# An RWKV recurrence of 64-token chunks: from 128x128 blocks, one direction after the other, to 64x64 quadrants with both directions and the next preparation interleaved

### What does this kernel compute?

```
def rwkv7_scan(r, w, k, v, a, b, s0):
    '''S_t = S_{t-1} (diag(w_t) + a_t b_t^T) + v_t k_t^T ; y_t = S_t r_t. inputs (2, B, L, H, N).'''
    def step(s, inp):
        r_t, w_t, k_t, v_t, a_t, b_t = inp
        sa = jnp.einsum('...vk,...k->...v', s, a_t)
        s = s * w_t[..., None, :] + sa[..., :, None] * b_t[..., None, :] + v_t[..., :, None] * k_t[..., None, :]
        return s, jnp.einsum('...vk,...k->...v', s, r_t)
```

```
X  = (I - strict(a b^T))^-1               (doubling over levels 1, 2, 4, ... 32)
u  = X (strict(a k^T) v + a S)
S' = decay * (S + b^T u + k^T v)
y  = incl(r b^T) u + incl(r k^T) v + r S  (only in the second sequence)
```

### What does the change do?

- **Blocks.** Every matrix of a chunk is 64x64 and lies in the quadrant of its chunk (partitions 0 to 63 or 64 to 127). Products of one sort run over 8 heads and 2 chunks in 16 matmuls of 64 rows, 64 weight columns and 64 moving columns. `in_chunk` alternates two quadrants on the diagonal, `by_position` goes through four (`QUADS`). One VectorE or ScalarE instruction then takes all 8 heads (128x512), where four streams had one each.
- **Algebra.** The corrected values U are computed from the state directly (`correct`), instead of forming a transition matrix, a state term and a corrected receptance first.
- **Order.** Direction 0 and direction 1 are two chains (`chain_unit`), and beside them the preparation of the next step (`prep_unit`) runs with operands in double buffers. `together` asks each chain for a piece in turn, and then one of the two preparations. Chain 1 starts after two such rounds, if there are preparations. Every piece waits only for the marks that it names.
- **Preparation.** The sums of squares of the keys are computed once for all four tiles (`key_sums`). Two products per unit, and two for the bonus in the second sequence, go to GpSimd. The transposes are part of `prep_unit`.
- **Constants.** A first set (`K2A`, 2246 columns, 1123 KB) is loaded before the stage; the rest (`K2`, 3240 columns, 1620 KB) after it, behind `uT`. The reload of 256 KB goes. The eight banks are named as four pairs, so that one instruction can read two of them.

`invert` and `Stream` stay, for the gated-delta branch. The core of the diff, with what the prediction speaks of:

```diff
-ARENA = 36928
+ARENA = 40512
...
+        pair = [ctx.enter_context(nc.psum_tensor(f"pair{i}", [P, 2, 512], F32)) for i in range(4)]
+        bank = [pair[i // 2][:, i % 2, :] for i in range(8)]
...
-            load(kc2, k2)
+            load(kc2[:, 0:K2A["all"]], k2[:, 0:K2A["all"]])
...
+            def key_sums():
+                sq = key_room.rearrange("p a (h n) -> p (a h) n", n=CH)
+                link(tt(key_room, bc[:, :, 512:1024], row("k_k").unsqueeze(1).to_broadcast([P, T2, 512]), ALU.mult))
+                link(tt(sq, sq, sq, ALU.mult))
+                link(nc.vector.tensor_reduce(rsk.rearrange("p a h -> p (a h)"), sq, AX, ALU.add))
+                return nc.vector.tensor_scalar(rsk, rsk, 1.0, EPS, ALU.mult, ALU.add)
+            dve_step(key_sums)
+            act_step(lambda: nc.scalar.activation(rsk, rsk, ACT_F.Sqrt))
+            dve_step(lambda: nc.vector.reciprocal(rsk, rsk))
...
+            def pe_after(fn, *marks):
+                if PE:
+                    for who, n in marks:
+                        PE.wait_ge(done[who], n)
+                    fn().then_inc(pe_done, 1)
+                c.pe += 1
+                return "pe", c.pe
...
+            QUADS = ((0, 0), (1, 1), (0, 1), (1, 0))
...
+                def by_position(w, A, B):
                     for i in range(4):
+                        for g, c_ in QUADS:
+                            last = mm(by_head[half[c_], 4 * g + i, w, :], A[half[g], i, half[c_]], B[half[g], i, half[c_]],
+                                      start=True, stop=True)
                     return last
-                return fn
+
+                def in_chunk(o, A, B):
+                    for q in range(RH):
+                        for c_ in range(2):
+                            last = mm(o[half[c_], q, :], A[half[c_], q, :], B[half[c_], q, :], start=True, stop=True)
+                    return last
+
+                def key_products():
+                    last = by_position(0, kT, aT)
+                    return by_position(1, kT, rT) if late else last
+                p = pe_after(key_products, *ready, *before)
...
+                    tt(Mt, by_head[:, :, 0, :], mask("nstrictT"), ALU.mult)
+                    link(tt(Xt, by_head[:, :, 0, :], mask("off0T"), ALU.mult))
+                    if late:
+                        tt(rb, by_head[:, :, 1, :], mask("inclT"), ALU.mult)
+                    both = chainmem[d][:, 1:3, :, :].rearrange("p a h n -> p (a h) n")
+                    return tt(both, both, eye.unsqueeze(1).to_broadcast([P, 2 * RH, CH]), ALU.add)
+                m_turned = dve_after(turned_masks, p)
...
+                def key_values():
+                    for q in range(RH):
+                        h = head_of(q)
+                        for c_ in range(2):
+                            last = mm(full[1][half[c_], h, :], ak[half[c_], q, :], v[half[c_], h, :], start=True, stop=True)
+                    return last
+                p_av = pe_after(key_values, m_x)
+                m_av = act_after(lambda: copy_act(av, full[1]), p_av)
...
+                for level in range(1, LEVELS):
+                    p = pe_after(lambda: in_chunk(full[0], Mt, X), m_x)
+                    m_y = dve_after(lambda: tt(Y, full[0], by8(k2a(f"lv{level}{d}", CH)), ALU.mult), p)
+                    yield
+                    if level < LEVELS - 1:
+                        p = pe_after(lambda: in_chunk(full[0], Xt, Y), m_y, m_xt)
+                        m_x = act_after(lambda: copy_act(X, full[0]), p)
+                    p = pe_after(lambda: in_chunk(full[1], Y, Xt), m_y, m_xt)
+                    m_xt = act_after(lambda: copy_act(Xt, full[1]), p)
...
+                for c_ in (first, 1 - first):
+                    hc = half[c_]
+
+                    def correct(g):
+                        for i in range(4):
+                            last = mm(full[0][hc, 4 * g + i, :], Wt[half[g], c_, i, :], N0[half[g], c_, i, :],
+                                      start=False, stop=(g == 1 and i == 3))
+                        return last
+                    p = pe_after(lambda: correct(0), p, m_n0)
+                    yield
+                    p = pe_after(lambda: correct(1), p)
+                    m_u = dve_after(lambda: nc.vector.tensor_copy(U[hc, :, :], full[0][hc, :, :]), p)
+                    yield
+
+                    def move():
+                        if c_ != first:
+                            state_values(c_)
+                        for i in range(4):
+                            for g in range(2):
+                                last = mm(moved[half[g], i, :], bb[hc, 2 * i + g, :], U[hc, 4 * g + i, :],
+                                          start=False, stop=(i == 3))
+                        return last
+                    p = pe_after(move, m_u)
+
+                    def update():
+                        link(tt(st, moved, N0[:, c_, :, :], ALU.add))
+                        if c_ == first:
+                            return tt(N0[:, 1 - c_, :, :], st, dcol[:, :, 1:2].to_broadcast([P, 4, CH]), ALU.mult)
+                        return tt(st, st, dcol[:, :, 2:3].to_broadcast([P, 4, CH]), ALU.mult)
+                    m_n0 = dve_after(update, p)
...
+                def unit_keys():
+                    link(nc.gpsimd.tensor_tensor(kk, k, row("k_k"), ALU.mult))
+                    return nc.gpsimd.tensor_tensor(heads(kk), heads(kk), rsk[:, T, :].unsqueeze(2).to_broadcast([P, RH, CH]),
+                                                   ALU.mult)
+                g_kk = pool_after(unit_keys, *room)
...
+                def exps():
+                    nc.scalar.activation(ic, b0[:, :], ACT_F.Exp, scale=exp_scale)
+                    return nc.scalar.activation(dcol, b1[:, 0:12].rearrange("p (a b) -> p a b", b=3), ACT_F.Exp,
+                                                scale=-exp_scale)
+                a_en = act_after(exps, p, m_keys)
+                p = pe_after(lambda: mm(b1[:, :], k2a(f"cumx{d}"), lw, start=True, stop=True), a_en)
...
+                def scaled():
+                    tt(kd, kd, ic, ALU.mult)
+                    tt(bb, bb, ic, ALU.mult)
+                    last = nc.vector.scalar_tensor_tensor(aa, kk, -1.0, aa, ALU.mult, ALU.mult)
+                    return tt(lw, r, lw, ALU.mult) if late else last
+                m = dve_after(scaled, a_ex, m_keys, *g_bonus)
...
+                while n and (n - 1, d) not in keys_used:
+                    yield
+
+                def turned_keys():
+                    turn4(b0, bb)
+                    return turn4(b1, kd)
+                p = pe_after(turned_keys, a_at, *m_rt)
...
+            def together(chains, preps):
+
+                chains, preps = list(chains), list(preps)
+                turn_ = 0
+                while chains or preps:
+                    for place, g in enumerate(list(chains)):
+                        if turn_ < 2 * place and preps:
+                            continue
+                        if next(g, g) is g:
+                            chains.remove(g)
+                    if preps:
+                        g = preps[turn_ % len(preps)]
+                        if next(g, g) is g:
+                            preps.remove(g)
+                        turn_ += 1
+
+            together([], [prep_unit(0, d) for d in range(2)])
+            for n in range(4):
+                together([chain_unit(n, d) for d in range(2)],
+                         [prep_unit(n + 1, d) for d in range(2)] if n < 3 else [])
...
-            load(k2c("reset16", T2 * P), k2[:, K2["reset16"]:K2["reset16"] + T2 * P])
...
             load(uT, u_dram)
+            load(kc2[:, 0:K2["all"]], k2[:, K2A["all"]:K2A["all"] + K2["all"]])
```

More of the change, by code:

```diff
@@ L927, in program @@
             get = Carve(arena)
-            kc2 = get(K2["all"])
+            kc2 = get(max(K2["all"], K2A["all"]))
             uT = get(KD, T2 * P)
@@ new lines, in program @@
+            low_rank_room = [bc[:, :, 1536 + P * j:1664 + P * j] for j in range(3)]
+            spare = Carve(ybT.rearrange("p a b -> p (a b)"))
+            bTs = low_rank_room[0:2]
+            kTs = [low_rank_room[2], spare(4, P)]
+            pool_room = spare(512)
+            after_mu = Carve(arena, work_at - nrow + ROW["mu"])
+            y = after_mu(TT, RH, CH)
+            products_room = [pool_room, after_mu(512)]
+            small = Carve(kc2, K2A["all"])
+            states = [small(4, CH) for _ in range(2)]
@@ L1044, in program @@
+            dcols = [[small(4, 3) for _ in range(2)] for _ in range(2)]
+            bonus, bonus_add, rsk, stat = small(TT, RH), small(2, RH), small(T2, RH), small(4, RH)
             if SP:
@@ L1051, in program @@
                 settle(POOL)
-                nc.gpsimd.memset(state.rearrange("p a b c -> p (a b c)"), 0.0).then_inc(pool_done, 1)
+                for d in range(2):
+                    last = nc.gpsimd.memset(states[d].rearrange("p b c -> p (b c)"), 0.0)
```

(23 more changed lines are left out.)

481 lines of the change are left out of this document (234 added, 247 removed).

### What does the profiler show before the change?

One profiled execution on the slowest core, in us unless ns is written; L12 is line 12 of the kernel. 1 busy time (PEld: TensorE's weight loads), 2 busy tenths in 40 slices (PEclk: granted clock), 3 DMA queues, 4 the chain that ended last, 5 costly groups with the idle time before them and its releaser, 6 DMA issues. The chain is left out here.

```text
span 3844.3 us, 36834 instructions
## 1 busy us (share of the span) xinstructions
PE 3212.1 (84%) x14306; PEld 2312.6 (60%) x14306; DVE 1341.1 (35%) x3692; ACT 529.4 (14%) x1287; POOL 21.2 (1%) x18
## 2 busy tenths in 40 slices
PE   5978899895989949596969696748887879999998
PEld 2466585364668424485868583337765357777775
DVE  0055231016423012465655564367775120000001
ACT  1023120002312010212121210112211010000000
POOL 0000000010000000000000000000000000000000
PEclk9966999996799979586767687857787969999999
DMA  4321333332134331000000001100000214444432
GB/s 163 141 111 44 131 153 121 142 143 110 55 121 154 142 116 71 17 1 1 1 1 1 1 1 53 66 0 1 1 1 6 106 66 153 153 153 153 152 151 80
DMA packets 25595, 311.29 MB, mean 81 GB/s; under 512 B 2634, under 2 KB 5074, under 8 KB 6738
## 3 DMA queue, kind: packets, MB, share of 16 engines
q1 hardware_dynamic: 25426, 308.95, 21.1%
HBM read 305.78 MB, written 3.16 MB: 80 GB/s over the span
## 5 line engine op out<-in xcount | busy, mean ns | idle before, releaser
L429 PE MATMUL bank<-weight_ring,arena 128*128 128x512 f32 (+5 forms) x1616 | 654.0, 566 | 41.6 <-DVE arena L976 14.6
L429 PEld LDWEIGHTS bank<-weight_ring,arena 128*128 128x128 f32 x1616 | 307.1, 197 | 384.5 <-issue 358.6
L1910 PE MATMUL bank<-arena,weight_ring 128*128 128x256 f32 x2048 | 447.5, 381 | 1.0 <-ACT arena L315 1.0
L1910 PEld LDWEIGHTS bank<-arena,weight_ring 128*128 128x128 f32 x2048 | 391.0, 191 | 61.7 <-issue 7.2
L864 PE MATMUL bank<-arena,weight_ring 128*128 128x256 f32 x1408 | 304.4, 379 | 2.1 <-issue 1.1
L864 PEld LDWEIGHTS bank<-arena,weight_ring 128*128 128x128 f32 x1408 | 267.4, 190 | 39.1 <-issue 1.5
L382 PE MATMUL bank<-constants,arena 128*128 128x128 f32 (+1 forms) x452 | 88.1, 380 | 216.9 <-DVE arena L365 76.3
L1930 DVE TENSOR_TENSOR arena<-bank,arena 128x512 f32<-128x512 f32 x32 | 22.1, 692 | 609.2 <-PE bank L1910 609.2
L1944 PE MATMUL bank<-weight_ring,arena 128*128 128x512 f32 x512 | 222.3, 592 | 0.0
L382 PEld LDWEIGHTS bank<-constants,arena 128*128 128x128 f32 (+1 forms) x452 | 81.3, 202 | 228.7 <-issue 226.0
L317 DVE COPY arena<-bank 128x512 f32<-128x512 f32 (+4 forms) x51 | 32.8, 644 | 452.4 <-PE bank L429 403.5
(11 more groups left out here) (375 smaller groups left out, 3727.6 us busy)
## 6 DMA issues: line engine op xcount, KB each, us to landing
weight_ring<-stream SPq DMA_DIRECT2D x133, 2048.0 KB, 7.3
weight_ring<-stream SPq DMA_DIRECT2D x4, 1024.0 KB, 4.8
arena<-rows_in SPq DMA_DIRECT2D x1, 3264.0 KB
weight_ring<-stream SPq DMA_DIRECT2D x2, 1152.0 KB, 5.2
arena<-constants SPq DMA_DIRECT2D x1, 2200.0 KB
arena<-bias_rows SPq DMA_DIRECT2D x2, 1024.0 KB
arena<-rows_in SPq DMA_DIRECT2D x2, 1024.0 KB
u_rest<-arena SPq DMA_DIRECT2D x1, 2048.0 KB, 6.3
```

What stands on the lines that cost most here:

```text
L429: last = nc.tensor.matmul(bank[b][:, 0:nn], left(k, m), w[:, k * n + h0:k * n + h0 + nn], start=(j == 0), stop=(j == kt - 1))
L1910: last = mm(bank[b][:, t * S:(t + 1) * S], w[:, ((2 * j + t) * KD + k) * P:((2 * j + t) * KD + k + 1) * P], tT[:, k, :], start=(k == 0), s ...
```

### How long did it take before?

| | us |
|---|---|
| median of the runs shown (2) | 3846.27 |
| lowest, highest | 3845.51, 3847.02 |
| the profiled execution, span | 3844.3 |
| PE busy in it | 3212.1 |
| DVE busy | 1341.1 |
| ACT busy | 529.4 |

### What happened to the run time?

The kernel now needs 11.1% less time.

| | before | after |
|---|---|---|
| median, us | 3846.27 | 3419.74 |
| lowest, highest | 3845.51, 3847.02 | 3418.87, 3420.62 |
| the profiled execution, span | 3844.3 | 3418.8 |
| ratio, 95% interval | | 0.8892 [0.8866, 0.8918] |

What follows compares the result with a forecast made beforehand. The prediction took the recurrence stage as PE-bound in one part and bound by chains of waits in another; 232 / 0.72 = 322, + 53 + 10 + 32 = 417 us against 766.8, loads -1, gave 3495 us, range 3400 to 3630.

Steps and rivals of the forecast that it cites:

- first preparation: Preparation ahead of the first step, alone: 32 us (26 to 38), before 36.1 + 7.0.
- The price of a matmul: 64x64 records in pairs of quadrants: 0.029 us each at 2.4 GHz, 0.054 at 1.2.
- Rivals 2 and 3: In steps at 1.2 GHz: diagonal pairs in one bank run singly, 3820 us, 0.13; no overlap at all, 3925 us, 0.04.
- Rival 4: In the products, four quadrants overlap by more than pairs: 25 us less; chance inside the forecast's 0.55.
- The clock: Mean granted clock in the four steps, taken as the stage's old 0.72: PE work 232 / 0.72 = 322 us.
- Rival 1: Pairs of quadrants overlap, but the clock stays at 1.2 GHz: 3586 to 3620 us; chance 0.28.
- The lower end: All at 2.4 GHz: 232 + 95 = 327 us for the stage, 3405 us for the kernel.
- (a): At a step's start chain 0 is alone while DVE does up to five masks: about 3 us.
- (b): In the preparation, `cumx` waits for exponentials emitted just before it and a table load: 4 us a step.
- (c): In the preparation, `scaled` on DVE waits for ACT, with the next Y queued behind: 3 us a step.
- (d): In the state part, DVE's copy of U and two updates stand between short matmuls: 3 us a step.
- (e): Chain 1's last two rounds run alone: 2 us a step.

Runs made afterwards that it cites:

- e1: Kernel after, with the inversion's products issued chunk 0 first for all eight heads, then chunk 1, so neighbours stay in one quadrant: 3570.65 us.
- e11: Kernel after, with the edits of e2 and e4 together: 3394.86 us, ratio 0.8830.
- e2: Kernel after, with products that went through four quadrants in turn going through two of one diagonal, then the other two: 3416.58 us.
- e5: Kernel after, with the edits of e1 and e4 together: 3463.08 us, ratio 0.9005.
- e4: Kernel after, with two `yield` added in `prep_unit`, so the `cumx` product and `scaled` come a turn later: 3388.08 us.
- e3: Kernel after, with chain 1 started in the same round as chain 0 in every step, without the lag: 3417.41 us.
- e8: Kernel after, with the `uT` load and 1123 KB of constants issued beside `finish_tile`, the rest together behind it: 3406.19 us.
- e12: As e4, with the key and bonus products of a preparation on VectorE again instead of GpSimd: 3385.17 us, ratio 0.8803.

### Why was the prediction right, and by what it was off?

The mechanism held: the work in pairs of quadrants, PE as the bound, and nearly every wait named. One term, the clock, was mis-sized. By the prediction's own sum, for the stage:

| term | forecast, us | measured, us |
|---|---|---|
| PE work of the steps at 2.4 GHz | 232 | 266.4 x 0.85 = 226 |
| clock | 0.72 | 0.85 |
| PE work in its own time | 322 | 266.4 |
| PE idle in the steps | 53 | 36.7 |
| first preparation | 32 | 23.6 |
| key sums | 10 | 9.3 |
| stage | 417 | 336.0 |

**The price of a matmul** was right. 0.029 us a record in pairs was taken from two places of the earlier trace rows, and is 0.029 over 128 records in a row and 25.66 / 863 = 0.030 over the last step's inversions. PE's work came out within 3% of 232 us.

**Rivals 2 and 3** fall on the same rows. L1193 pairs the quadrants of the diagonal in one bank, and they run together: in e1, where they don't alternate, the price rises to 0.047 us at 2.4 GHz and 0.090 at 1.2. The Trainium skill ("TensorEngine Tiling (Array Packing)", Gotcha 1) says that different row tiles cannot access one PSUM bank at the same time; here neighbours lie in different row halves and write one bank, and the 0.029 us a record disagrees. What the prediction takes from the Trainium skill's "PSUM — Partial Sum Buffer" was measured there with two different engines, so it did not bear on two matmuls.

**Rival 4** holds in kind, 0.015 us a record in four quadrants, but not in size: 5 to 7 us (e11), not 25, and what it is worth while the waits are there e2 can't tell. A part of the difference is its price: two quadrants in different banks already take 0.024 us a record, not 0.029, so that four save 1408 x 0.009 = 13 us of PE work. That the rest falls beside waits of PE is likely, not shown.

**The clock** is the step that was mis-sized, and it carries more than half of the error: 226 / 0.72 - 266 = 48 of 81 us. "I take the stage's old mean of 0.72" read the stretch of 64-row products at 0.50 as a property of small forms. e1 and e5 show that it is also one of what went before. Small forms in pairs or alone hold 2.4 GHz; behind the waits at `cumx` of 2.68 us the clock of the kernel after fell in the first and third steps and stayed up in the second. Where it fell, the form decided how long for: the pairs had it back about 3 us later in the first step, single quadrants only after some 50. Windows of the kernel after, at that wait and from the first step's end through the second step's inversions (the last one holds the wait of 2.68 us at 1690.40, at 0.99):

```profile
1613.40:1616.40 3.00, 2.90 (x20) 1.40 (x22) 0.00 (x0) 0.61 (x3) 0.00 (x0) 0.53 0.00 0
1616.40:1626.40 10.00, 8.62 (x246) 7.66 (x242) 3.46 (x6) 3.37 (x6) 0.00 (x0) 0.97 0.01 3
1653.90:1674.30 20.40, 18.83 (x282) 13.05 (x284) 10.36 (x17) 2.79 (x5) 0.00 (x0) 0.52 0.01 2
1674.40:1701.60 27.20, 23.14 (x594) 20.02 (x590) 12.48 (x19) 11.05 (x20) 5.08 (x4) 0.99 0.01 2
```

Rival 1, all at 1.2 GHz, is out at 0.85. The lower end, all at 2.4 GHz, gave 327 us for the stage; 336 were measured, but with less stall and a lower clock than that sum had.

**The stalls**, point by point, over the four steps: (a) the start of a step, forecast 12 us, 10.5 by L1186 and L1234, 2.3 of it in small waits; (b) `cumx`, 12 forecast in three steps, 8.0 measured, since only the first of the two preparations waits for the table load, 2.68 us each time, and the second finds it done; (c) `scaled`, 9 forecast in three steps, 7.9; (d) the state part, 12 forecast, 7.2, and 1.7 in the products behind the inversion; (e) chain 1 alone, 8 forecast, nothing seen. All kinds but (e) were named rightly. What was missed in them is that they can lower the clock behind them: e4 took 15.9 us of waits away and 32 us of time.

**The last step** has no preparation and PE idles 10.2 us in it, where 8 were forecast; the others idle 8 to 10, where 15 were.

**The first preparation** was 8 us shorter. Its timeline in the kernel after begins with

```profile
1560.37 2.08 PE L1358 MATMUL pair<-arena,constants 64*128 64x512 f32 x4 [10.00 <-DVE arena L1118]
...
1581.47 2.44 PE L1433 MATMUL pair<-constants,arena 128*128 128x128 f32 x20 [1.15 <-DVE arena L1426]
```

The low-rank matmuls of the two directions use different row halves: four records of 512 columns in 2.08 us at 1.2 GHz, where the sum had 4 x 0.87 = 3.5. And the clock rose before its last transposes (20 records in 2.44 us, 0.12 each), so the mean was 0.59.

**VectorE, ScalarE, GpSimd.** VectorE 33.0 to 36.7 us a step (36 to 43 forecast), ScalarE 23 to 24 beside a preparation (25), GpSimd 1.0 to 1.3 us a product (1.1). None is on the path by its length.

**The loads.** The first constants took 7.45 us from their issue to the next one (10.0 before), so -2.6 rather than -4.9: halving the bytes doesn't halve the time. The stage begins only 0.4 us earlier (1551.00, before 1551.40); 0.6 of the other 2 us lie ahead of the load, which is issued at 1348.33 where it was 1347.71, and where the rest went is open. At the other end of the stage the reload's wait fell from 3.39 to 1.01 us. The second load took 6.6 us (6.2 forecast):

```profile
1910.79 0.34 SPq L312 DMA_DIRECT2D arena<-u_rest  x1
1918.54 0.34 SPq L312 DMA_DIRECT2D arena<-constants  x1
1925.14 0.33 SPq L312 DMA_DIRECT2D arena<-rows_in  x1
```

**What stays open**: why the clock falls behind one wait and not behind another of the same length, and why it comes back within a few us in one place and after 20.4 in another (the first and third of the windows above). The pairs of the inversion are not what is slow there: the stretch holds state products, low-rank products of 64 rows (L1358, L1359) and rounds through four quadrants, the pairs (L1234, then L1193) begin only at 1669.30, and the clock is back some 6 us later. No run tells these apart. Nor does any run separate the 64x64 blocks from the shorter algebra: the experiments price the order of issue and the interleaving, and how the 334 us of PE's busy time divide between blocks and algebra is not shown. It is also open why two quadrants in different banks take 0.024 us a record (e2) and two in one bank 0.029.

### What carries over to other kernels?

Small matmuls gain fully from quadrants only if neighbours in the queue lie in different ones: the loop order was worth 151 us here, and 75 once the waits were moved. When two chains and a preparation share the engines in one program order, put each wait on another engine a turn behind the instruction that it waits for, so that ready work is queued ahead of it; then look at the granted clock behind each remaining gap, which can cost nearly as much as the gaps (13 us beside 18 in e4). Read a low clock over full PE first as a question of what came before: the form alone did not forbid the high clock here, but it decided how long a fall lasted. And compare the clocks of two traces before you read a small difference in time as the price of an edit (e2).

### What did the runs show of the hardware that was not expected?

- Four quadrants in turn: 0.015 us a 64x64 float32 record at 2.4 GHz, two on the diagonal in one bank 0.029, one about 0.06 in `correct`.
- One quadrant for 16 records and then the other (e1): 0.047 us a record, not 0.058. That the records on both sides of a change overlap is likely, but no run separates it.
- The clock can stay at 1.2 GHz for 68.00 us of 68.00 busy (e1, single quadrants, after a wait of 2.67 us), and be held at 0.98 over 45.5 us by the same records.
- The same wait of 2.68 us at the same place in the program lowered the clock in the first and third steps and not in the second, in the kernel after, e2, e3 and e8 alike.
- One of the eight L1381 on VectorE took 1221 ns in the kernel after (median 685); all eight of this instruction (L1380 there) take 678 to 692 in e12, without the products on GpSimd. It starts at 1763.17, during a product on GpSimd (1762.57, 1.27 us). Two of the eight L1250 took 1.02 us instead of 0.42, both during such products. A mask that reads a bank (L1241 at 1641.12) took its usual 0.69 us beside one. In all 1.7 us of VectorE here.
